# The order of copy and exponentials on ScalarE within an attention step

### What is the reference?

```python
def masked_probs(s, mask, sink=None):
    s = jnp.where(mask, s, -jnp.inf)
    m = jnp.max(s, axis=-1, keepdims=True)
    if sink is not None:
        m = jnp.maximum(m, sink)
    m = jnp.where(jnp.isfinite(m), m, 0.0)
    e = jnp.exp(s - m)
    denom = jnp.sum(e, axis=-1, keepdims=True)
    if sink is not None:
        denom = denom + jnp.exp(sink - m)
    return e / jnp.where(denom > 0, denom, 1.0)
...
    s = jnp.einsum('bqgrd,bkgd->bgrqk', qb, kb).astype(jnp.float32) * (d ** -0.5)
    p = masked_probs(s, mask, sink)
    o = jnp.einsum('bgrqk,bkgd->bqgrd', p.astype(vb.dtype), vb)
```

### Which lines change?

In each step of the attention loop of ScalarE, two pieces of program change places. Before, step s makes the exponentials of unit s and then copies the transposed probabilities of unit s-1. After, it copies those of unit s-1 and then makes the exponentials of unit s. The waits of each piece, its operands and the other engines' programs stay as they are.

```diff
--- before.py
+++ after.py
@@ -1580,6 +1580,14 @@
                 def attend(sec, between=None):
                     us = SECTION[sec]
                     for s in range(len(us) + 3):
+                        if 1 <= s <= len(us):
+                            u = us[s - 1]
+                            n = ub + u["n"]
+                            act.wait_ge(turned, n + 1)
+                            if n >= 2:
+                                act.wait_ge(pv_made, n - 1)
+                            act.activation(probsT[:, n % 2, :, 0:P * u["nb"]], bank[:, 4:6, 0:P * u["nb"]], ACT.Copy
+                                           ).then_inc(turned_out, 1)
                         if s < len(us):
                             u = us[s]
                             n = ub + u["n"]
@@ -1596,14 +1604,6 @@
                                                          ACT.Exp, bias=nbias[:, n % 4, side:side + 1],
                                                          accum_out=den[:, n % 4, side:side + 1])
                                 ins.then_inc(exped, 1)
-                        if 1 <= s <= len(us):
-                            u = us[s - 1]
-                            n = ub + u["n"]
-                            act.wait_ge(turned, n + 1)
-                            if n >= 2:
-                                act.wait_ge(pv_made, n - 1)
-                            act.activation(probsT[:, n % 2, :, 0:P * u["nb"]], bank[:, 4:6, 0:P * u["nb"]], ACT.Copy
-                                           ).then_inc(turned_out, 1)
                         if s >= 3 and us[s - 3]["end"]:
                             u = us[s - 3]
                             qt = u["qt"]
```

### Where does the old version spend its time?

How to read it: one execution, slowest core, us unless ns; L and a number is a source line. 1 busy time by engine, 2 the same in 40 slices (tenths; PEclk the granted TensorE clock), 3 DMA queues, 4 the chain that set the end, 5 groups by cost and what they waited for, 6 DMA issues and landing times.

```text
span 3362.5 us, 36976 instructions
## 1 busy us (share of the span) xinstructions
PE 3248.0 (97%) x14532; PEld 2077.9 (62%) x14532; DVE 1470.0 (44%) x2922; ACT 680.1 (20%) x1418; POOL 148.8 (4%) x106
## 2 busy tenths in 40 slices
PE   8999999999999999999999999999999999999998
PEld 3445345433433575755866888848467478578887
DVE  2352114212113747736634544355584475254533
ACT  2132020000003425313021000032451331210000
POOL 3400010000000000000000000000000000000000
PEclk9999998999999999999999999999999999999999
DMA  6020725999996121120222222212202112222221
GB/s 243 32 81 32 263 100 198 409 409 409 408 409 238 44 94 39 39 81 26 88 75 75 87 90 91 94 50 88 75 8 88 50 65 99 69 77 80 91 91 69
DMA packets 118636, 433.43 MB, mean 129 GB/s; under 512 B 13120, under 2 KB 13888, under 8 KB 117696
## 3 DMA queue, kind: packets, MB, share of 16 engines
q1 hardware_dynamic: 114768, 417.91, 33.4%
q10 hardware_dynamic: 3696, 13.16, 1.0%
HBM read 427.87 MB, written 3.15 MB: 128 GB/s over the span
## 4 chain that ended last, share of the span: by engine, by line
PE 85%; DVE 6%; DMA 4%; ACT 2%; issue 1%; DVEq 1%; POOL 0%; ACTq 0%; SPq 0%
PE bank L622 83%; DMA arena<-in_stream 2%; DMA ring<-in_stream 2%; PE bank L1218 2%; DVE arena L2215 1%; DVE arena L2240 1%; DVE arena L2237 0%; DVEq L2214 0%; DVE arena L2265 0%; DVE bank L2206 0%; DVE bank L2202 0%; ACT arena L1558 0%; ACT arena L1630 0%; DVE arena L2051 0%; ACT arena L1595 0%
## 5 line engine op out<-in xcount | busy, mean ns | idle before, releaser
L622 PE MATMUL bank<-arena 128*128 128x256 f32 (+14 forms) x5448 | 937.3, 382 | 35.9 <-issue 9.6
L622 PEld LDWEIGHTS bank<-arena 128*128 128x128 f32 (+4 forms) x5448 | 597.2, 169 | 334.6 <-issue 207.2
L622 PE MATMUL bank<-h,ring 128*128 128x256 f32 (+1 forms) x2000 | 668.5, 486 | 3.0 <-ACT rstd L1641 1.7
L622 PEld LDWEIGHTS bank<-h,ring 128*128 128x128 f32 x2000 | 377.4, 190 | 255.0 <-issue 224.0
L622 PE MATMUL bank<-arena,ring 128*128 128x256 f32 (+2 forms) x1888 | 514.3, 426 | 5.0 <-DVE y L1920 3.5
L622 PEld LDWEIGHTS bank<-arena,ring 128*128 128x128 f32 (+1 forms) x1888 | 336.2, 186 | 166.7 <-issue 122.3
L622 PE MATMUL bank<-ring,arena 128*64 128x512 f32 (+2 forms) x1184 | 285.4, 610 | 21.1 <-ACT arena L1441 11.6
L622 PE MATMUL bank<-y,ring 128*128 128x256 f32 (+1 forms) x800 | 253.9, 473 | 1.5 <-DVE y L2001 1.5
L622 PE MATMUL bank<-y,arena 128*128 128x256 f32 (+1 forms) x1032 | 231.8, 381 | 0.0
L1779 POOL TENSOR_TENSOR sq<-sq 128x512 f32<-128x512 f32 (+1 forms) x62 | 78.9, 1273 | 3145.4 <-ACT sq L1422 3145.4
L622 PEld LDWEIGHTS bank<-ring,arena 128*64 128x64 f32 (+2 forms) x1184 | 91.2, 140 | 203.3 <-issue 163.0
(11 more groups left out here) (302 smaller groups left out, 2513.6 us busy)
## 6 DMA issues: line engine op xcount, KB each, us to landing
ring<-in_stream SPq DMA_DIRECT2D x629, 512.0 KB, 4.6
arena<-in_stream SPq DMA_DIRECT2D x168, 512.0 KB, 12.6
x<-in_xT ACTq DMA_DIRECT2D x1, 2048.0 KB, 11.2
arena<-in_memT ACTq DMA_DIRECT2D x2, 1024.0 KB, 6.9
outT<-h ACTq DMA_DIRECT2D x8, 256.0 KB, 2.2
arena<-in_ctxT ACTq DMA_DIRECT2D x1, 1024.0 KB, 5.4
y<-in_inv ACTq DMA_DIRECT2D x1, 1024.0 KB, 4.9
memory_kv<-arena ACTq DMA_DIRECT2D x1, 1024.0 KB, 3.9
```

The source lines that it names most:

```text
L622: ins = pe.matmul(out, lhsT, rhs, start=start, stop=stop, skip_group_check=loose)
```

### How fast was the old version?

| | us |
|---|---|
| median of 2 runs | 3372.14 (3365.02 to 3379.25) |
| the profiled execution's own time | 3364.28 |
| its span | 3362.5 |
| TensorE busy, matmul (PE) | 3248.0 (97%) |
| VectorE busy (DVE) | 1470.0 (44%) |
| ScalarE busy (ACT) | 680.1 (20%) |
| exponentials, line 1595, 288 instructions | 142.3 |
| copies of the transposed, line 1605, 152 instructions | 98.0 |
| transposes, line 1218, 672 matmuls | 108.0 |

### What happened to the run time?

Change in run time: +4.4%.

| | before | after |
|---|---|---|
| median of the runs, us | 3372.14 (2 runs) | 3521.94 (3520.26 to 3523.61, 2 runs) |
| ratio after to before, 95% interval | | 1.0435 (1.0394 to 1.0477) |
| span of the profiled execution, us | 3362.5 | 3518.4 |
| mean granted clock of TensorE | 0.991 | 0.974 |

A forecast was written before the change was run, and what follows sets the result against it. TensorE was taken to bound the attention stages before the change; afterwards a serial loop per unit loses 66.5 us per layer, 133 us for both, giving 3505 us, with 8 chances in 10 between 3460 and 3545.

The forecast's parts named there:

- The loop's length: Attention units, exponentials to copy before the next unit's exponentials: 3.1 us at 256 keys, 4.8 at 512 against 3.07.
- The sum over the sections: Loss per layer: first stage 7 us, second 39, latent 14, cross-attention 6.5; 66.5 us, or 133 for both layers.
- The rest of the kernel only shifts: Outside the attention stages, the kernel moves in time, with no loss added to the 133 us.
- What still overlaps: In the attention loop, only score products, masks, maxima and value products still overlap; no size given.
- The opening: Attention stages before the change: TensorE bounds them; while it transposes unit s-1, ScalarE exponentiates unit s.
- The other side: Attention: loop hidden behind TensorE's work, earlier copies release value products sooner; near 3358 us; within 2%: 0.04, faster: 0.01.

### Why was the prediction right, and where a step was off?

**The main cause.** ScalarE carries out its instructions in order. A unit is one block of 128 queries, in most units with two heads, and its 128 to 512 keys. With the copy of unit s-1 ahead of the exponentials of unit s, the exponentials wait for transposes that wait for scaling that waits for the exponentials of unit s-1: one unit's exponentials, reciprocal, scaling, transposes and copy must end before the next unit's exponentials start. In cross-attention the copies moved from 2.20 to 3.16 us apart, with 512 keys in the three-branch section from 3.07 to 4.78. With the copy of unit s-2 in that place, which puts copies and exponentials back into their old order on ScalarE, the kernel took 3362.18 us against 3521.94, no different from the kernel before (ratio 0.9992, 0.9969 to 1.0014). So the loss goes with this order.

The exponentials had everything they needed long before: in the kernel after, the maximum of a cross-attention unit is made at 1816.80 to 1817.49 us and its exponentials start at 1820.89, 3.4 us later, behind the copy.

```profile
1816.80 0.69 DVE L2215 TENSOR_REDUCE arena<-bank 128x2 f32<-128x512 f32 x1 [0.37 <-PE bank L622]
...
1820.89 0.47 ACT L1603 ACTIVATE arena<-bank,arena 128x256 f32<-128x256 f32 x1
```

The Trainium skill, in "TensorE: Matmul & The Clock Gate", section "Architectural detail: the array is 16× 32×32, not 1× 128×128", calls the queues of ScalarE and VectorE strict FIFO; the trace agrees, with those 3.4 us.

**The loop's length: right.** It was read as a sum of durations in the trace of the kernel before: 3.1 us per unit at 256 keys and 4.8 at 512. Measured: 3.16 and 4.78. That the copy counts in full was shown by making every copy twice: a cross-attention unit grew by 0.68 us for a second copy of 0.60 and a drain instruction ahead of it, and the kernel by 150 us (a single run), while in the old order the same copies cost the kernel only about 16 us. The other terms were read from the traces.

**The sum over the sections: right in all, with terms that offset each other.** The forecast summed the loss over the sections to 66.5 us per layer (7, 39, 14 and 6.5) or 133 us. At full clock, as far as the traces tell, the sections lost 8.1, 39.0, 13.8 and 7.9 us in layer 0, and 134.9 us in both layers. That 133 came so near is partly luck. In cross-attention the old distance was taken as 2.4 us, which is 19.30 us over eight units with the section's two ends (TensorE's busy 17.04 us are 2.13 a unit); steady copies stood 2.20 us apart, so a unit lost 0.96 us and not 0.8. Latent attention in layer 1 lost 11.3 us and not 14, as its end was slow before the change already (4.77 us for the last unit, 2.51 in layer 0). The steps of the first section in which TensorE makes value projections did hide the loop, as forecast: 4.75 us from copy to copy before and after.

**"The rest of the kernel only shifts": right.** The sections grew by 156.0 us together and the span by 155.9.

**What still overlaps: off in one part.** Score products were to overlap with the loop. TensorE makes those of unit s+1 ahead of the transposes of unit s-1, and both wait for the exponentials of unit s-1. So score products stand in the loop beside reciprocal and scaling, and the longer branch counts. With 512 keys in the three-branch section that is the scaling. In latent attention, where a unit has eight score products, it is the score products: the scaling ended at 1602.80 us, but the transposes started at 1603.44, right behind them.

```profile
1601.74 1.76 PE L622 MATMUL bank<-arena 64*128 64x384 f32 x8 [1.42 <-ACT arena L1603]
1601.92 0.88 DVE L2237 TENSOR_SCALAR arena<-arena 128x512 f32<-128x512 f32 x2
...
1603.44 1.09 PE L1218 MATMUL bank<-cst,arena 128*128 128x128 f32 x8
```

Copies of 512 keys are 5.23 us apart there, against 4.78 in the three-branch section. The sum priced these units by their old, longer distance and came out near. The opening, too, was loose: before the change ScalarE's exponentials (in cross-attention 1746.22 to 1747.15 us) ran beside value and score products of TensorE, and the transposes of the unit ahead followed at 1747.28.

**The step that was off: the clock was left out.** The sum was made at TensorE's full clock; the measured 3521.94 us is 17 us above the forecast 3505. As far as the traces tell, about 21.3 us of the 156 come from TensorE at its lower clock, mainly in units of 128 keys and at the ends of the sections. A unit of 128 keys took 2.70 us in the three-branch section, a loss of 1.15 where 0.7 had been estimated; with TensorE kept busier by making value products twice, the same units took 2.45, with transposes of 0.44 instead of 0.69 us. So the estimate at full clock was low as well (0.9 and not 0.7), and 0.25 is the clock's. With those products made twice the granted clock of the first two sections was 0.97 and 0.94 instead of 0.85 and 0.87; the kernel's time (3516.31 us) can't be told from 3521.94. The end of the first section shows it plainest: its last copy came 2.52 us behind the one ahead before, and 4.77 us after. Between them stand eight products of the merge behind the section. In TensorE's timeline of the kernel before they took 1.99 us:

```profile
1153.05 1.99 PE L622 MATMUL bank<-h,ring 128*128 128x256 f32 x8
```

and in that of the kernel after 3.78 us:

```profile
1162.09 3.78 PE L622 MATMUL bank<-h,ring 128*128 128x256 f32 x8
```

**The other side did not come.** The prediction's strongest way to a faster kernel was that copies no longer stand behind 1.4 us of exponentials. They don't, but they stand behind transposes instead: ScalarE's idle time ahead of copies rose from 146.8 to 336.8 us.

### What carries over to other kernels?

In a loop that is pipelined by hand over engines, ask of each engine in turn: does the instruction that waits depend, through other engines, on the one that this engine issued last? If it does, the step is a loop of one unit, and its length is the sum of the durations and handovers on it, which the trace of the kernel before already shows; compare that with the distance of the units now. Placing the piece that waits behind independent work gives the overlap back; letting it serve an older unit in the same place of the step is the same remedy, since what counts is the order of the engine's stream and not how the steps are written. Look also for a second branch of the loop: where an engine makes other work ahead of a piece of the loop, the longer of the two counts. And a bottleneck engine left with gaps may lose clock on top of them.

### What did the runs show of the hardware?

TensorE's lower clock came with gaps in its work, in a kernel whose profile has TensorE busy for 94% of the span. TensorE's timeline of the kernel after, first section, ahead of the fall:

```profile
1146.23 0.65 PE L1218 MATMUL bank<-cst,arena 128*128 128x128 f32 x4 [0.15 <-DVE arena L2237]
1146.81 0.66 PE L622 MATMUL bank<-arena 128*64 128x128 f32 x8
1148.48 0.49 PE L622 MATMUL bank<-arena 64*128 64x128 f32 x4 [1.01 <-ACT arena L1603]
1149.34 0.66 PE L1218 MATMUL bank<-cst,arena 128*128 128x128 f32 x4 [0.36 <-DVE arena L2237]
1149.92 0.99 PE L622 MATMUL bank<-arena 128*64 128x128 f32 x8
...
1152.44 1.12 PE L1218 MATMUL bank<-cst,arena 128*128 128x128 f32 x4
```

It had waited about 1 us for exponentials in each 3.1 us, and the scores had just become those of 128 keys (0.49 us); then the same eight value products took 0.99 instead of 0.66 us, and the next transposes 1.12 instead of 0.66. Cross-attention has gaps too (0.70 us in 3.16) and stayed at a granted clock of 1.00; no run shows why. Extra matmuls in the gaps brought the clock of layer 0's first two sections from 0.85 and 0.87 to 0.97 and 0.94, with no loss of time that could be measured (3516.31 us against 3521.94), and longer gaps, with every copy made twice, brought it to 0.73 and 0.71. The Trainium skill ("TensorE: Matmul & The Clock Gate", "What's actually happening") says that the clock has two rates, 1.2 and 2.4 GHz, and is set by how busy TensorE has recently been; the trace agrees, with four transposes at 0.66 or 1.12 us and eight products of 256 columns at 1.99 or 3.78.
